# Moving the first loads of x to other DMA queues, and the load of the fifth tile to an earlier signal

### What does this kernel compute?

```python
def hybrid_layer(x, ...):
    h = rmsnorm(x, pre_g)
    z = h @ w_in                      # 1024 -> 6160 columns
    a_u, a_v, a_gate, b_q, b_k, b_v, b_gate, b_lr = split(z)
    # A: gated spatial unit in chunks of 128 positions
    a_out = gelu(a_u) * (tril(w_s) @ layernorm(gelu(a_v)) + b_s) * silu(a_gate)
    # B: gated linear attention, 4 heads, chunks of 64; decay from the low-rank columns
    log_a = log_sigmoid(b_lr @ w_a2 + b_a2) / 16
    o = rmsnorm(gla_chunked(b_q, b_k, b_v, log_a), b_norm_g)
    b_out = o * silu(b_gate)
    return x + rmsnorm(concat(a_out, b_out) @ w_out, post_g)
```

### What does the change do?

x of tile 1 is issued by SyncE right behind tile 0, x of tiles 2 and 3 by ScalarE behind the constants and the gain. GpSimd issues no x any more, so its queue goes from lr to v0. SyncE waits for ag0 instead of ag1 before it loads x of tile 4. TensorE's order puts low rank 2 behind v block 0, and ScalarE's order follows it.

```diff
 def list_of_uses(ntiles):
-    uses += [("Bs", 0), ("hT", 0), ..., ("hT", 2), ("gl", 1), ("hT", 3), ("lr", 2)]
-    uses += [("v0", 0), ("gl", 2), ("lr", 3), ("v0", 1), ("gl", 3), ("v0", 2), ("v0", 3)]
+    uses += [("Bs", 0), ("hT", 0), ..., ("hT", 2), ("gl", 1), ("hT", 3)]
+    uses += [("v0", 0), ("lr", 2), ("v0", 1), ("gl", 2), ("lr", 3), ("v0", 2), ("gl", 3), ("v0", 3)]
 # SyncE
         load_xn(0)
+        load_xn(1)
         sy.dma_start(out=bsr, in_=b_s[:, :]).then_inc(ld_bs, 16)
...
         sy.wait_ge(s_Q, 2)
         sy.wait_ge(s_wTb, 1)
-        sy.wait_ge(ld_w["ag1"], 16)
+        sy.wait_ge(ld_w["ag0"], 16)
         load_xn(G)
 # TensorE
         transposed_h(3)
+        by_token("v0", 0)
         low_rank(2)
-        by_token("v0", 0)
+        by_token("v0", 1)
         gate(2)
         low_rank(3)
-        by_token("v0", 1)
+        by_token("v0", 2)
         gate(3)
-        by_token("v0", 2)
         by_token("v0", 3)
 # ScalarE
         se.dma_start(out=gt[:, :], in_=pre_g[:, :]).then_inc(ld_gt, 16)
+        for t in (2, 3):
+            se.dma_start(out=xn_[t], in_=x[t * 128:(t + 1) * 128, :]).then_inc(ld_x[t], 16)
         se.dma_start(out=nba2[:, :], in_=b_a2[:, :]).then_inc(ld_ba2, 16)
...
         copy_v(0, 0)
+        decays_q(0)
         copy_lr(3)
         log_decay(2)
         copy_v(0, 1)
-        decays_q(0)
+        decays_k(0)
         copy_v(0, 2)
         log_decay(3)
-        decays_k(0)
         copy_v(0, 3)
 # GpSimd
-        def load_x(t):
-            ge.dma_start(out=xn_[t], in_=x[t * 128:(t + 1) * 128, :]).then_inc(ld_x[t], 16)
...
         load_weights(("lr",))
-        load_x(1)
-        load_x(2)
-        load_x(3)
         load_weights(("v0",))
         load_weights(("q",))
```

More of the change, by code:

```diff
@@ L56, in list_of_uses @@
     uses = []
-    uses += [("Bs", 0), ("hT", 0), ("Bs", 1), ("lr", 0), ("hT", 1), ("gl", 0), ("lr", 1), ("hT", 2), ("gl", 1), ("hT", 3), ("lr", 2)]
-    uses += [("v0", 0), ("gl", 2), ("lr", 3), ("v0", 1), ("gl", 3), ("v0", 2), ("v0", 3)]
+    uses += [("Bs", 0), ("hT", 0), ("Bs", 1), ("lr", 0), ("hT", 1), ("gl", 0), ("lr", 1), ("hT", 2), ("gl", 1), ("hT", 3)]
+    uses += [("v0", 0), ("lr", 2), ("v0", 1), ("gl", 2), ("lr", 3), ("v0", 2), ("gl", 3), ("v0", 3)]
     uses += [("q", 0), ("q", 1), ("q", 2), ("q", 3), ("k", 0), ("k", 1), ("kdT", 0), ("sc", 0), ("k", 2), ("v1", 0), ("kdT", 1), ("sc", 1),
```

### Where does the old version spend its time?

One profiled execution on the slowest core, in us unless ns is written; L12 is line 12 of the kernel. 1 busy time (PEld: TensorE's weight loads), 2 busy tenths in 40 slices (PEclk: granted clock), 3 DMA queues, 4 the chain that ended last, 5 costly groups with the idle time before them and its releaser, 6 DMA issues.

```text
span 530.9 us, 13535 instructions; the slowest of 8 cores (528.6 to 530.9 us)
## 1 busy us (share of the span) xinstructions
PE 508.8 (96%) x5092; PEld 342.2 (64%) x5092; DVE 282.0 (53%) x582; ACT 295.9 (56%) x581; POOL 254.5 (48%) x262
## 2 busy tenths in 40 slices
PE   3799999799999999999999999999999999999995
PEld 1486567687456667585767658476775857676672
DVE  3647486154234547374564647464463746646362
ACT  3664664456432755556475656637565564656461
POOL 5690152357633545536354553625455363536441
PEclk9999999989999999999999999999999999999999
DMA  7999999973252322322332231242223113312011
GB/s 193 173 170 168 183 168 171 188 128 116 94 167 89 100 62 90 50 82 61 70 101 62 91 79 54 61 86 84 60 90 81 61 54 69 101 21 95 17 41 41
DMA packets 42082, 51.40 MB, mean 97 GB/s; under 512 B 31201, under 2 KB 31329, under 8 KB 42018
## 3 DMA queue, kind: packets, MB, share of 16 engines
q1 hardware_dynamic: 36546, 31.74, 21.9%
q0 software_dynamic: 4896, 18.38, 20.4%
q10 hardware_dynamic: 576, 0.40, 0.2%
HBM read 51.73 MB, written 8.39 MB: 113 GB/s over the span
## 4 chain that ended last, share of the span: by engine, by line
PE 83%; DVE 5%; DMA 5%; issue 2%; ACT 2%; POOL 2%; another core or an unknown queue 1%; DVEq 0%; ACTq 0%; POOLq 0%; SPq 0%
PE pb L393 28%; PE pb L382 27%; PE po L498 18%; DMA xn<-x 2%; DMA wreg<-x 2%; PE pb L441 1%; PE pb L473 1%; PE po L462 1%; PE po L457 1%; DMA boT<-bo 1%; PE pb L428 1%; POOL edk L1176 1%; PE pb L406 1%; PE pb L515 1%
## 5 line engine op out<-in xcount | busy, mean ns | idle before, releaser
L393 PE MATMUL pb<-hT,wi_ag 128*128 128x128 bf16 x1024 | 61.5, 222 | 3.0 <-ACT vg L709 3.0
L393 PEld LDWEIGHTS pb<-hT,wi_ag 128*128 128x128 bf16 x1024 | 59.9, 99 | 3.3 <-issue 3.1
L393 PE MATMUL pb<-hT,wi_au 128*128 128x128 bf16 x1024 | 59.9, 219 | 0.0
L382 PE MATMUL pb<-wi_v,hT 128*128 128x512 bf16 x256 | 59.8, 386 | 0.0
L393 PEld LDWEIGHTS pb<-hT,wi_au 128*128 128x128 bf16 x1024 | 58.2, 98 | 1.8 <-issue 0.6
L382 PE MATMUL pb<-wi_bg,hT 128*128 128x512 bf16 x256 | 58.2, 379 | 0.0
L382 PE MATMUL pb<-wi_av,hT 128*128 128x512 bf16 x256 | 58.0, 379 | 0.0
L1213 POOL TENSOR_TENSOR xr<-xr,t 128x1024 f32<-128x1024 f32 x15 | 35.2, 2350 | 38.0 <-DVE t L1009 38.0
L1176 POOL TENSOR_TENSOR edk<-cs 128x256 f32<-128x256 f32 (+1 forms) x44 | 40.3, 948 | 25.9 <-DVE cs L898 25.9
L1199 POOL TENSOR_TENSOR usg<-usg,t 128x1024 f32<-128x1024 f32 x13 | 30.7, 2359 | 34.0 <-DVE t L973 34.0
L498 PE MATMUL po<-wreg,boT 128*128 128x512 bf16 x192 | 45.4, 379 | 0.9 <-DVE boT L954 0.9
(11 more groups left out here) (198 smaller groups left out, 958.5 us busy)
## 6 DMA issues: line engine op xcount, KB each, us to landing
xr<-x SPq DMA_DIRECT2D x16, 512.0 KB, 4.3
out<-xr SPq DMA_DIRECT2D x15, 512.0 KB, 2.7
xn<-x SPq DMA_DIRECT2D x12, 512.0 KB, 5.0
wreg<-w_out POOLq DMA_DIRECT2D x2, 2048.0 KB, 31.7
wi_v<-w_in POOLq DMA_DIRECT2D x2, 1024.0 KB, 19.1
wi_bg<-w_in POOLq DMA_DIRECT2D x2, 1024.0 KB, 29.1
wi_av<-w_in POOLq DMA_DIRECT2D x2, 1024.0 KB, 39.6
wi_au<-w_in POOLq DMA_DIRECT2D x2, 1024.0 KB, 48.0
```

Source lines behind the costliest of these rows:

```text
L382: ins = te.matmul(pt[:, :], lhsT=hT[:, c, :], rhs=wi[what][:, c, :], start=(c == 0), stop=(c == 7))
L393: ins = te.matmul(pt[:, j * 128:(j + 1) * 128], lhsT=wi[what][:, c, j * 128:(j + 1) * 128], rhs=hT[:, c, :], start=(c == 0), stop=(c == 7))
```

### How fast was the old version?

| | |
|---|---|
| time, median of 3 runs | 531.49 us (531.21 to 531.56) |
| profiled execution, its own time | 531.98 us |
| its span on the slowest core | 530.9 us (cores 528.6 to 530.9) |
| granted TensorE clock, all cores | 0.990 to 0.998 of full speed |
| TensorE busy | 508.8 us (96%) |
| ScalarE, VectorE, GpSimd busy | 295.9, 282.0, 254.5 us |
| TensorE busy in 0 to 7, 7 to 14, 14 to 21 us | 0.17, 5.01, 4.71 us |
| TensorE busy in 80 to 112 us | 28.49 of 32 us |
| TensorE busy in 131 to 525 us | 392.30 of 394 us |
| DMA rate in 7 to 14, 14 to 80 us | 248, 169 to 173 GB/s |

### What did the forecast say?

The prediction took TensorE as the bound, computing almost without a gap after the first 21 us except around 102 us. It summed 531.5 - 4.7 (tile 4) - 0.5 (start) = 526.3 us, range 524.2 to 528.6.

### Did it help?

Change in run time: +0.8%.

| | before | after |
|---|---|---|
| time, median | 531.52 us | 535.88 us |
| ratio to before, 95% interval | | 1.008 (1.0066 to 1.0094) |
| span of the slowest core, profiled execution | 530.9 us (core 4) | 534.7 us (core 6) |
| spans of all cores | 528.6 to 530.9 us | 530.3 to 534.7 us |
| first v block starts, slowest core | 21.00 us | 30.10 us |

One execution of six, in which a whole die ran at a lower clock (600.02 us), is left out of the ratio; the median of the other five is 535.73 us. The kernel became 0.8% slower; 526.3 us, 1% faster, had been forecast.

A forecast was written before the change was run, and what follows sets the result against it.

The forecast's parts named there:

- The gain at tile 4: Around 102 us, earlier x of tile 4 removes a stall: 5.4 us, less 0.7 for later ag1, leaving 4.7.
- the term for the start: At the kernel's start, earlier x may give 2 us, mostly turning into waiting for weights; counted as 0.5 us gain.
- The strongest way to slower: At the start, x of tiles 2 and 3 lands with v0, some 6 us later: 532.5 us; chance of slower 0.06.

### Why was the prediction wrong?

The main cause of the measured outcome: the changed loads made the start 9.0 us later. With v0 and q issued at once on GpSimd's queue, x of tiles 2 and 3 shared the DMA engines with them, and the gate bias sat behind that x on ScalarE's queue. The first q block on the slowest core started at 39.11 us instead of 30.08 (on all eight cores at 35.41 to 39.11 instead of 27.57 to 30.08). With the loads of x put back on GpSimd's queue ahead of v0 and all else as changed, the kernel took 527.18 us against 531.62 for the kernel before; as changed it took 535.88 against 531.52. So these loads cost about 8.8 us, twice the 4.4 us that the rest of the change gives.

1. **The gain at tile 4 was sized rightly, but only for the signal by itself.** The prediction counted 5.4 us lost at 102 us, less 0.7 us for ag1 landing later beside x: 4.7. With the kernel before changed only so that SyncE waits for ag0 instead of ag1, it took 527.25 us, 4.4 below the kernel before, and TensorE waited 0.67 us for ag1. The stretch from the au products of tile 2 to the av products of tile 3 took 8.15 us instead of 13.46, 5.31 less. So both parts of this term came out. That ag1 would land 2 us later was a guess; it landed at 93.6 instead of 92.0 us.

2. **The step that failed is the term for the start, counted as 0.5 us of gain.** The argument was that x of tile 1 comes earlier and that weights would then set the pace. Tile 1 did come 1.66 us earlier (squares at 9.30 instead of 10.96). But VectorE gets to hT of tile 1, which TensorE needs next, only behind the mean and the scaling of tile 2, and the v block comes behind tile 3; those tiles came 2.70 and 5.22 us later. So the term was no gain of 0.5 us but a loss of 9.0. Ahead of v0 in one queue, x of tile 3 was there for its squares at 15.02 and v0 landed at 20.6; with x on other queues beside v0 both came at about 20. v0 gained next to nothing for it: issued at 2.4 instead of 4.0, it landed at 20.4 instead of 20.6. With the bias moved ahead of x, and v0, q and k issued only as the roots of tiles 1, 2 and 3 were done, the squares of tiles 2 and 3 started at 12.73 and 14.59 us on the same queues, against 17.81 and 22.43 with the bias moved alone. The Trainium skill, "DMA: Bandwidth & Descriptors", section "Queues, rings and completion order", states that a DMA engine takes turns between the queue rows that have work for it, a packet at a time. The traces agree as far as they reach: x of tile 3 and v0 on separate queues landed together at 20 us. No run here shows the turns themselves.

3. **The bias was not in the sum at all.** The diff puts 1 MB of x in front of a 2 KB load on ScalarE's queue. Its time to landing went from 6.8 to 20.3 us, and VectorE idled 7.85 us for it. VectorE works in order: the mean of tile 2 came next in line, at 24.14 us, though that tile's squares had ended at 17.07. With only the bias moved ahead of x, the changed kernel took 533.97 us: about 2.0 of the 4.4 us lost. The Trainium skill, "DMA: Bandwidth & Descriptors", in the same section, states that each DMA engine consumes a queue's descriptors in ring order. The trace agrees: the bias landed at 23.9 us, behind x of tile 3, whose squares began at 20.24.

4. **The two terms were added, and they do not add.** SyncE loads x of tile 4 after a signal from the weights and after the constant's sum, which VectorE adds up from TensorE's products. With TensorE 9.1 us late there, that sum ends at 95.5 us, when ag1 has landed (91.9). The earlier signal then does nothing that shows: with the old one put back the changed kernel took 536.69 us, a ratio to the kernel before of 1.0081 against 1.008. So the changed loads cost 5.1 us beside the old signal (536.69 against 531.62) and 8.8 beside the new one. The stall still went, because TensorE came later to the place where it had waited: it was 9.12 us late ahead of that place and 4.35 behind it, and 4.35 is the measured loss of 4.4.

5. **The strongest way to slower had been named, with 0.06 for all ways to slower.** It said that x of tiles 2 and 3 would land with v0, some 6 us later. That is what happened to tile 3, 5.22 us late; tile 2 was 2.70 us late. Its time, 532.5, was 3.4 us too low. It left out the bias; with the bias moved ahead of x, 533.97 us were measured, 1.5 above it.

How much of the 8.8 us is the shared transfer and how much the bias depends on the order of undoing: moving the bias first gave 2.0 us (535.88 to 533.97, each against the kernel before beside it), and putting x back after that 6.8 (to 527.18). The bias late with x on time was not run.

### What carries over to other kernels?

In the changed kernel the DMA engines' busy share was 0.83 or more in every stretch of 2 us from 4 to 24 us. Moving x from GpSimd's queue to SyncE's and ScalarE's then brought tile 1 1.66 us earlier, tiles 2 and 3 2.70 and 5.22 us later, and v0 0.2 us earlier: it decided who waits. So the order in which the consumers need the data should stay the order in which the engines get it; here one queue with x ahead of v0 did that, at 527.18 us. Before a large load is put into a queue, look at every small load behind it and at the in-order engine that waits for that one. And where an event waits for two signals, a gain from one of them holds only as long as the other stays early.

### What did the runs show of the hardware?

In the kernel with the bias ahead of x and v0 held back to the root of tile 1, the spans of the profiled execution fell into two groups: 528.1, 528.3, 529.1 and 528.7 us on cores 0, 2, 4 and 6, and 524.7, 524.7, 524.8 and 524.4 on cores 1, 3, 5 and 7. On the even cores the first v block started at 23.40 to 23.82 us, on the odd ones at 18.62 to 19.71. v0 was issued at 11.35 to 11.97 on the even cores and at 9.99 to 10.83 on the odd ones. The even cores' x of tile 0 was late as well (squares at 7.38 to 7.58 against 5.75 to 6.09).

The groups do not go by even and odd: in the six other executions of this kernel one core of each pair (0 and 1, 2 and 3, 4 and 5, 6 and 7) took 1.0 to 6.3 us longer than the other, in some pairs the even core and in some the odd one. The profiled executions of all four kernels that load the first x by SyncE's and ScalarE's queues agree: in each pair the squares of tile 0 began at 5.58 to 6.38 us on one core and at 7.22 to 7.89 on the other. In the three that load x of tiles 1 to 3 by GpSimd's queue the two cores of a pair were at most 0.88 us apart there. What holds back one core of a pair was not tested.
